# Gate sums in two passes of split values, a first tile in thirds, and squares added on VectorE, in one step of a hybrid decoder

### What does this kernel compute?

```python
def rmsnorm(x, g):
    xf = x * lax.rsqrt(jnp.mean(x * x, axis=-1, keepdims=True) + EPS)
    return xf * g
# gated linear attention: log gates, and keys weighed by the gates of all later tokens
g_log = log_sigmoid(g_low @ W['gla_w_alpha'] + W['gla_b_alpha']) / GLA_TAU
b = cumsum(g_log); ke = k * exp(b[-1] - b); s = exp(b[-1]) * s + ke.T @ v
# SSD: decay between the tokens of a chunk
cum = cumsum(dt * a); decay = exp(where(mask, cum[i] - cum[j], -inf))
# the layer's joints
x = x + merged @ w_mix_out
x = x + attention(rmsnorm(x)) ; x = x + swiglu(rmsnorm(x)) ; y = rmsnorm(x)
```

### What was edited?

- The gate sums take G and its running sum RS split into f32r parts (Gh, Gl, RSh, RSl), and the triangle and the ones in f32r. A sum is two or four one-pass matmuls instead of one or two f32 ones. ScalarE makes the high parts, VectorE the low ones, tile by tile among the log gates; the first two tiles are split once the fifth tile's gates are done. RS is kept for every tile now, so there is one addition more.
- Token tile 0 is loaded, rounded, squared and split in three groups of columns; its squares have three buffers instead of two.
- Before the second, third and last norm, VectorE adds the tiles of squares; the ones matmul follows over one tile (the last norm: over the sum of seven tiles and over the eighth).
- The samples' decays in SSD are one matmul over a masked product made by VectorE, instead of 16.

```diff
+        Gh = at("Gh", "KEA", [P, PT, 512], F32R)
+        Gl = at("Gl", "GA", [P, PT, 512], F32R)
+        RSh = [at(f"RSh{c}", *(("L", [P, 512], F32R, c // 2 * LBUF + 8 + c % 2 * 512) if c < 4 else ("XR", [P, 512], F32R, LBUF + (c - 4) * 512)))
+               for c in range(PT - 1)]
+        RSl = at("RSl", "L", [P, PT - 2, 512], F32R, 4 * LBUF)
...
-        SQP = KEA[:, PRE:PRE + 2 * T].rearrange("p (i n) -> p i n", i=2)
+        SQP = [KEA[:, PRE:PRE + T], KEA[:, PRE + T:PRE + 2 * T], XR[:, 0:T]]
...
-            sp.dma_start(raw(0)[:, 0:DT // 2], first_w[:, 0:DT // 2]).then_inc(S("first_half_in"), 16)
-            load_x(0)
+            for g, (c0, n) in enumerate(GROUPS):
+                sp.dma_start(hX[:, 0, c0:c0 + n], I["xP"][:, 0, c0:c0 + n]).then_inc(first_x[g], 16)
+                if g == 0:
+                    sp.dma_start(raw(0)[:, 0:DT // 2], first_w[:, 0:DT // 2]).then_inc(S("first_half_in"), 16)
...
             for k in range(DT):
-                pe.wait_ge(S("h_lo"), k + 1)
+                if k:
+                    pe.wait_ge(S("h_lo"), k + 3)
...
+                        if k == 0 and name == "lx0":
+                            pe.wait_ge(S("h_lo"), g + 1)
...
-                mm = pe.matmul(out, m_gt[:], G[:, c, fs], start=True, stop=c == PT - 1)
+                pe.matmul(out, m_gt_r[:], Gh[:, c, fs], start=True, stop=False)
+                mm = pe.matmul(out, m_gt_r[:], Gl[:, c, fs], start=False, stop=c == PT - 1)
                 if c < PT - 1:
-                    mm = pe.matmul(out, ones[:], RS[:, c, fs] if c < PT - 2 else G[:, PT - 1, fs], start=False, stop=True)
+                    pe.matmul(out, ones_r[:], RSh[c][:, fs], start=False, stop=False)
+                    mm = pe.matmul(out, ones_r[:], RSl[:, c, fs] if c < PT - 2 else Gl[:, PT - 1, fs], start=False, stop=True)
...
                 begin("sgs")
-                for h in range(SH):
-                    da = DTT[0:LS, 1, PT + 1, h:h + 1].broadcast_to([LS, LS])
-                    mm = pe.matmul(bank("sgs")[0:LS, h * LS:(h + 1) * LS], da, m_le[0:LS, 0:LS], start=True, stop=True)
-                done(mm, "sgs")
+                pe.wait_ge(S("segs"), 1)
+                done(pe.matmul(bank("sgs")[0:LS, 0:SH * LS], ones[0:LS, 0:LS], RMS.rearrange("p h i -> p (h i)"),
+                               start=True, stop=True), "sgs")
...
-            def norm_sum(i, count):
-
-                begin(f"n{i}")
-                for k in range(DT):
-                    pe.wait_ge(S("nsq"), count + k // 2 + 1)
-                    mm = pe.matmul(bank(f"n{i}")[:, 0:NO], ones[:], NSQ[:, k], start=k == 0, stop=k == DT - 1)
-                done(mm, f"n{i}")
...
+            def norm_sum(i):
+                pe.wait_ge(S("norm_acc"), i)
+                total(f"n{i}", [NSQ[:, 0]])
+
+            def last_norm():
+
+                begin("n3")
+                pe.wait_ge(S("norm_acc"), 3)
+                pe.matmul(bank("n3")[:, 0:NO], ones[:], NSQ[:, 0], start=True, stop=False)
+                pe.wait_ge(S("nsq"), 2 * NC4 + DT)
+                done(pe.matmul(bank("n3")[:, 0:NO], ones[:], NSQ[:, DT - 1], start=False, stop=True), "n3")
...
+            def gates_hi(c):
+                act.wait_ge(S("g_full"), PT - c)
+                if c == PT - 1:
+                    act_to(RSh[c - 1][:], G[:, c], ACT.Copy)
+                if c < PT - 2:
+                    act_to(RSh[c][:], RS[:, c], ACT.Copy)
+                act_to(Gh[:, c], G[:, c], ACT.Copy).then_inc(S("g_hi"), 1)
             for c in range(PT - 1, -1, -1):
                 gate_ln(c)
                 if c == PT - 2:
                     copy_out("k1", QK[:, 1, 2:4])
+                if c == 2:
+                    gates_hi(PT - 1)
+                    gates_hi(PT - 2)
                 if c < PT - GA_AHEAD:
                     decays(PT - GA_AHEAD - 1 - c)
+                    gates_hi(c + 2)
+            gates_hi(1)
+            gates_hi(0)
...
+            def tokens_lo(k, cols, count):
+                dve.wait_ge(S("h_hi"), count)
+                dve.wait_ge(S("sq0"), count)
+                stt(Hl[:, k, cols], hX[:, k, cols], PV[:, k, V_NMIX:V_NMIX + 1], Hh[:, k, cols].bitcast(F32), MUL, SUB).then_inc(
+                    S("h_lo"), 1)
+            for g, (c0, n) in enumerate(GROUPS):
+                tokens_lo(0, slice(c0, c0 + n), g + 1)
+                if g == 0:
+                    dve.wait_ge(S("first_hi"), 1)
+                    tt(lo_of("lx0")[:, 0:DT // 2], raw(0)[:, 0:DT // 2], hi_of("lx0")[:, 0:DT // 2].bitcast(F32), SUB).then_inc(
+                        S("first_lo"), 1)
...
+            def gates_lo(c):
+                dve.wait_ge(S("g_hi"), PT - c)
+                if c < PT - 2:
+                    tt(RSl[:, c], RS[:, c], RSh[c][:].bitcast(F32), SUB)
+                link(tt(Gl[:, c], G[:, c], Gh[:, c].bitcast(F32), SUB))
                 dve.sem_inc(S("g"), 1)
...
-            def residual(names, scale, row, width=2):
-
+            def residual(names, scale, row, squares, width=2):
+
+                def add_squares(c):
+
+                    dve.wait_ge(S("nsq"), squares + c + 1)
+                    if c:
+                        link(tt(NSQ[:, 0:width], NSQ[:, 0:width], NSQ[:, width * c:width * c + width], ADD))
                 for c, name in enumerate(names):
+                    if c:
+                        add_squares(c - 1)
+                    if c == DT - 1:
+                        dve.sem_inc(S("norm_acc"), 1)
...
+                if width == 2:
+                    add_squares(NC4 - 1)
+                    link(tt(NSQ[:, 0], NSQ[:, 0], NSQ[:, 1], ADD))
+                    dve.sem_inc(S("norm_acc"), 1)
```

More of the change, by code:

```diff
@@ L213, in plan @@
         unit(f"fd{u}", ("job", f"fd{t}") if k == FT - 1 else ("half", None))
-    jobs += ["fd0", "n3"] + [f"fd{t}" for t in range(1, DT)]
+    jobs += [f"fd{t}" for t in range(DT)] + ["n3"]
     return units, jobs
@@ L271, in build_program @@
         sizes = {"raw": SLOTS * DT * P, "hi": HI_SLOTS * DT * P, "h_lo": DT * T, "h_hi": DT * T, "HTA": 2 * D,
-                 "KEA": PT * 512, "L": 7 * LBUF, "XR": PT * 512, "GA": 4 * D, "MG": DT * NO}
+                 "KEA": PT * 512, "L": 7 * LBUF, "XR": PT * 512, "GA": 4 * D, "MG": DT * NO, "ones": P, "m_gt": P}
         places, end = {}, 0
@@ L315, in build_program @@
         HS = SG[:, 0].rearrange("p h v -> p (h v)").rearrange("p (s f) -> p s f", s=2)
-        ident, ones, m_le, m_gt = (sb(n, [P, P]) for n in ("ident", "ones", "m_le", "m_gt"))
+        ident, m_le = (sb(n, [P, P]) for n in ("ident", "m_le"))
+        ones_f, m_gt_f = (at(f"{n}_f", n, [P, P]) for n in ("ones", "m_gt"))
+        ones_r, m_gt_r = (at(f"{n}_r", n, [P, P], F32R) for n in ("ones", "m_gt"))
+        ones, m_gt = (tile[:].bitcast(F32) for tile in (ones_r, m_gt_r))
+        Gh = at("Gh", "KEA", [P, PT, 512], F32R)
[3 more added lines that the diff above has]
+        RSl = at("RSl", "L", [P, PT - 2, 512], F32R, 4 * LBUF)
         PV = sb("PV", [P, DT, NV])
@@ L423, in build_program @@
         w_in = [S(f"w_in{i}") for i in range(SLOTS)]
+        first_x = [S("xp_in0"), S("first_x1"), S("first_x2")]
         def bank(name):
@@ L558, in select @@
                                         base=base, channel_multiplier=cm))
-            for tile in (ones, m_le, m_gt):
+            for tile in (ones_f, m_le, m_gt_f):
                 link(pool.memset(tile[:], 1.0))
@@ L565, in _ @@
             select(m_le, ALU.is_ge, 0, -1, 1)
-            select(m_gt, ALU.is_ge, -1, 1, -1)
+            select(m_gt_f, ALU.is_ge, -1, 1, -1)
+            pool.tensor_copy(ones_r[:], ones_f[:])
+            link(pool.tensor_copy(m_gt_r[:], m_gt_f[:]))
             link(pool.memset(EPSC[:], EPS))
@@ L1167, in _ @@
                 if c == 0:
-                    norm_sum(1, 0)
+                    norm_sum(1)
             pe.wait_ge(S("kv_back"), 48)
@@ L1191, in _ @@
                 if c == 0:
-                    norm_sum(2, NC4)
+                    norm_sum(2)
                 owned(f"fu{c}", XG)
@@ L1206, in _ @@
                 done(mm, f"fd{t}")
[L1207 to L1211, removed]
+            last_norm()
             assert at_job[0] == len(JOBS)
@@ L1251, in _ @@
             act_to(ST[:, 0:1], ST[:, 0:1], ACT.Copy)
-            act.wait_ge(S("first_half_in"), 16)
-            act_to(hi_of("lx0")[:, 0:DT // 2], raw(0)[:, 0:DT // 2], ACT.Copy).then_inc(S("first_hi"), 1)
             act.wait_ge(S("pv_in"), 16)
-            for k in range(DT):
[L1256 to L1261, removed]
+            for g, (c0, n) in enumerate(GROUPS):
+                cols = slice(c0, c0 + n)
+                act.wait_ge(first_x[g], 16)
+                act_to(Hh[:, 0, cols], hX[:, 0, cols], ACT.Copy, scale=PV[:, 0, V_NMIX:V_NMIX + 1]).then_inc(S("h_hi"), 1)
+                if g == 2:
+                    act_to(hO[:, 0], hX[:, 0, PRE:T], ACT.Copy, scale=PV[:, 0, V_NMIX:V_NMIX + 1])
```

(55 more changed lines are left out.)

### What does the profiler show before the change?

One profiled execution on the slowest core, in us unless ns is written; L12 is line 12 of the kernel. 1 busy time (PEld: TensorE's weight loads), 2 busy tenths in 40 slices (PEclk: granted clock), 3 DMA queues, 4 the chain that ended last, 5 costly groups with the idle time before them and its releaser, 6 DMA issues.

```text
span 828.0 us, 16346 instructions; the slowest of 8 cores (822.3 to 828.0 us)
## 1 busy us (share of the span) xinstructions
PE 800.8 (97%) x5890; PEld 752.6 (91%) x5890; DVE 416.0 (50%) x675; ACT 298.3 (36%) x544; POOL 39.5 (5%) x57
## 2 busy tenths in 40 slices
PE   3998999999999999999999999999999999999996
PEld 3898999999879988899899999999689989999996
DVE  3888788887473273201456666877353111222111
ACT  6747786877984232011323122222030121000100
POOL 1011211111010000000000000000000000000000
PEclk9999999999999999999999999999999999999999
DMA  8723442343502245235332424334969727888884
GB/s 236 242 77 115 141 119 103 99 155 116 166 27 84 85 147 150 70 122 176 111 115 77 136 77 130 101 120 129 316 232 294 247 98 254 269 287 281 285 276 148
DMA packets 39377, 132.68 MB, mean 160 GB/s; under 512 B 6289, under 2 KB 7313, under 8 KB 38786
## 3 DMA queue, kind: packets, MB, share of 16 engines
q1 hardware_dynamic: 35378, 118.75, 44.6%
q0 software_dynamic: 1376, 7.37, 2.7%
q10 hardware_dynamic: 2544, 5.51, 2.1%
HBM read 127.32 MB, written 4.29 MB: 159 GB/s over the span
## 4 chain that ended last, share of the span: by engine, by line
PE 86%; DVE 5%; ACT 3%; DMA 3%; issue 3%; DVEq 0%; SPq 0%; ACTq 0%
PE PS L658 30%; PE PS L644 21%; PE PS L1203 5%; PE PS L796 5%; PE PS L837 5%; PE PS L690 4%; PE PS L711 3%; DMA W<-wch 2%; PE PS L635 2%; PE PS L858 2%; PE PS L747 1%; DVE L L1691 1%; ACT L L1219 1%; DMA hX<-xP 1%; PE PS L1162 1%
## 5 line engine op out<-in xcount | busy, mean ns | idle before, releaser
L644 PE MATMUL PS<-Hh,Wh 128*128 128x344 f32 x392 | 128.2, 327 | 3.6 <-DVE Wl L1694 3.6
L644 PE MATMUL PS<-Hl,Wh 128*128 128x344 f32 x392 | 126.6, 323 | 0.0
L644 PE MATMUL PS<-Hh,Wl 128*128 128x344 f32 x392 | 126.4, 322 | 0.0
L658 PEld LDWEIGHTS PS<-hO,W 128*128 128x128 f32 x1024 | 121.3, 190 | 5.5 <-issue 4.9
L658 PE MATMUL PS<-hO,W 128*128 128x136 f32 x1024 | 124.7, 280 | 0.5 <-DVE RZ L1691 0.5
L658 PE MATMUL PS<-L,W 128*128 128x136 f32 x832 | 97.7, 279 | 0.3 <-DVEq L2196 0.3
L658 PEld LDWEIGHTS PS<-L,W 128*128 128x128 f32 x832 | 97.0, 190 | 0.7 <-issue 0.7
L644 PEld LDWEIGHTS PS<-Hh,Wh 128*128 128x128 f32 x392 | 74.8, 191 | 4.4 <-issue 4.4
L644 PEld LDWEIGHTS PS<-Hl,Wh 128*128 128x128 f32 x392 | 74.8, 191 | 0.0
L644 PEld LDWEIGHTS PS<-Hh,Wl 128*128 128x128 f32 x392 | 74.8, 191 | 0.0
L1219 ACT ACTIVATE L<-PS 128x336 f32<-128x336 f32 (+3 forms) x96 | 32.0, 366 | 53.3 <-PE PS L807 24.4
(11 more groups left out here) (359 smaller groups left out, 1417.2 us busy)
## 6 DMA issues: line engine op xcount, KB each, us to landing
W<-wch SPq DMA_DIRECT2D x211, 512.0 KB, 4.9
hX<-xP SPq DMA_DIRECT2D x8, 516.0 KB, 11.3
XR<-xT ACTq DMA_DIRECT2D x5, 448.0 KB, 3.6
L<-xT ACTq DMA_DIRECT2D x3, 448.0 KB, 3.6
GA<-memT SPq DMA_DIRECT2D x2, 512.0 KB, 19.0
L<-vs POOLq DMA_DIRECT2D x1, 1024.0 KB, 12.2
HA<-kts POOLq DMA_DIRECT2D x1, 1024.0 KB, 16.6
HA<-k_scr POOLq DMA_DIRECT2D x1, 1024.0 KB, 20.5
```

The costliest lines, as they stand in the source:

```text
L644: mm = pe.matmul(bank(f"{name}:{g}")[0:m, 0:n], A[:, k], X[:, k, c0:c0 + n], start=k + p == 0, stop=k == DT - 1 and p == 2)
L658: mm = pe.matmul(bank(job)[:, i * n:(i + 1) * n], raw(u)[:, k], X[:, k], start=k == 0, stop=k == DT - 1)
```

### What were the times without the change?

| | us |
|---|---|
| median of 3 runs (828.64 to 849.12) | 830.23 |
| profiled execution, its own time | 829.61 |
| span in its trace (slowest core; the cores 822.3 to 828.0) | 828.0 |
| TensorE matmuls busy, share of the span | 800.8, 97% |
| VectorE | 416.0, 50% |
| ScalarE | 298.3, 36% |
| TensorE's share of the chain that ended last | 86% |

### What was expected?

TensorE, busy for 97% of the span, was taken to bound the kernel nearly everywhere. Savings of 5.2 + 3.2 + 1.4 + 0.8 + 4 = 14.6 us, less about 1 us for late sums, gave 816 us, range 811 to 824.

### What happened to the run time?

Run time went down by 0.71%.

The kernel after takes 822.94 us (median; before 829.43 in the same session): the ratio is 0.9929, with a 95% interval of 0.9914 to 0.9943. That is 6.5 us less (4.7 to 7.1 by the interval), where 14 us were forecast.

A forecast was written before the change was run, and what follows sets the result against it.

The forecast's parts named there:

- a loss of 0.40 us per step: Later log gates' sums: two f32 matmuls take 0.87 us between steps, four passes 0.47; about 5.2 us saved in all.
- sums that come late: Allowance of about 1 us, taken off the 14.6 us of summed savings.
- The danger named in the prediction: All seven first gate sums wait about 2.6 us for splits, 18 us, and the earlier start is lost: about 838 us.
- the start, counted as 4 us: First tile in thirds: first product near 8 us instead of 13.11 us; 4 us counted of those five.
- the next tiles still come at the pace of loads, ScalarE and VectorE: Limit on the earlier start's gain, for which 4 us of five were counted.
- 3.2 + 1.4 + 0.8 = 5.4 us: Savings: second and third norm sums 1.6 us twice, last norm 1.4 us, SSD's sample decays as one matmul 0.8 us.
- the joints: The norm sums and the samples' decays, forecast at 1.6 us twice, 1.4 us and 0.8 us.

### Why was the prediction wrong?

**The main cause of the outcome.** Making the gate sums in one-pass matmuls was counted as 5.2 us. The matmuls gave it: a step of 24 key products and a sum takes 3.31 instead of 3.71 us. The stage as a whole became 1.0 us longer all the same, 59.2 instead of 58.2 us, because the low parts of the last gate tiles stand in VectorE's queue ahead of two things that TensorE needs sooner: the split of the second key weights and the product that gives back a PSUM bank. TensorE stood idle for 3.6 us there and then did 24 matmuls in 4.59 instead of 2.84 us, most of them at half clock: 3.6 + 1.75 is 5.35 us, as much as the sums had saved. At the end of the stage another 0.6 us went to a shorter wait for a bank; these losses together, about 6 us against 5.2, are most of the 1.0 us by which the stage grew. With the same work and only the order on ScalarE and VectorE changed, the long wait was 0.8 us, the stage took 54.9 us, and the undisturbed cores of the session took 814.9 us where the kernel before took 823.5. With the f32 sums put back there was no such wait, a step took 3.71 us again, and the kernel took 1.2 us less than one that has splits and wait, and 4.3 us more than the reordered one (3.3 less and 1.5 more in the median of the four cores with more clock).

**The step that failed first: that a loss of 0.40 us per step, over twelve sums of two products and two of one, makes 5.2 us of the time.** It was right for TensorE and wrong as a sum for the stage, which came out at -1.0 us. The forecast did look at the split work, but only at the sums that need it ("sums that come late", 1 us). The sums were hardly late. What came late was other work, behind the splits in the same two queues, which needs none of them. The danger named in the prediction, that all seven first sums wait for about 2.6 us each, didn't come; one wait of 3.6 us did.

**The step that failed next: the start, counted as 4 us.** The first product does come earlier, at 7.9 instead of 12.2 us in the median of the cores, as the forecast said. But the first stage's last matmul begins at 36.5 instead of 36.9 us, and the products of the next weights begin at 72.0 instead of 72.2. The third token tile's low part begins at 17.3 us in both kernels, though not for one reason. Before, the squares of that tile waited 0.4 to 0.9 us on every core for one of two buffers; after, with a third buffer, that wait is gone, but ScalarE begins the tile 0.8 us later and on most cores waits for its load (DMA engines busy for 0.99 to 1.00 of the time up to 19 us). That the two come out at the same time looks like chance. An early start can only win the time by which TensorE lagged behind the tiles: from the third tile's low part, at 17.3 + 1.3 us, six tiles at TensorE's own 2.85 us (18 matmuls, at 101 in 16 us) end at 35.7 us, only 1.2 us before the 36.9 of the kernel before. That is the whole room that was there. The forecast wrote that "the next tiles still come at the pace of loads, ScalarE and VectorE", and took off 1 us for it where nearly all had to go. With VectorE's additions of squares left out, which shortens its work up to the last low part by 3.2 us, the stage ended no earlier; with the first tile loaded whole again and two buffers, the next weights' products began at 71.9 us, no later.

**What held.** The squares added on VectorE and the samples' decays in one matmul were counted as 3.2 + 1.4 + 0.8 = 5.4 us. They gave 5.2: 1.6 us each at the second and third norm (1.85 to 0.23 us in the chain, for the second), 1.4 us over the last products (from 42.2 to 40.8 us) and 0.57 at the decays, whose one matmul took 0.31 us where about 0.1 had been assumed. The additions hid behind TensorE's next products, as expected.

**The sum as it came out.** 5.2 from the joints, 0.2 from the start and -1.0 from the gates make 4.4 us, near the 4.5 us by which the median core became faster. That they agree so well is in part luck: these are single executions, and the cores differ by more. By the first key product the median core was 0.3 us behind that of before (234.64 against 234.35 us), the 0.2 us gone again. From the samples' decays to the last matmul the fastest cores took 332.5 instead of 337.2 us, 4.65 us less, which is the two norms and the last products; single cores gained 2.9 to 7.9 us, as some of them, before or after, had half the clock behind the decays or waited for loads of weights. From the start of the last matmul on, every core took about 0.6 us less, for which no run gives a reason. The timed 6.5 us are of the slowest core; in the profile of before that is a core with both, a granted clock of 0.86 from 478 to 490 us and 1.2 us of waits for weights. Why the clock fell there on some cores only stays open.

### What carries over to other kernels?

Work that is moved from the bound engine to another is paid in that engine's queue order, and the bill may come at an instruction that has nothing to do with the moved work: list what stands behind the new instructions in the same queue, and who waits for it, the return of PSUM banks included. Here the split of the weights alone, taken sooner, left a wait of 3.7 us, because the bank still came late; the product that gives back the bank had to move too. And an earlier start is worth no more than the lag that the engine had behind its next inputs; read when the second and third inputs arrive, and what each of them waits for, before counting it.

### What did the runs show of the hardware?

A wait of 3.6 us of TensorE, up to whose end its clock was granted in full (1.00 from 262.0 to 266.5 us), was followed by 24 matmuls at 4.59 instead of 2.84 us, with a granted clock of 0.69 over the next 5.5 us; where the same wait was 0.8 us, they took 3.08, with a granted clock of 1.00. So this wait cost nearly half as much again as its own length. The Trainium skill (TensorE: Matmul & The Clock Gate, section What's actually happening) says that an idle array gets half of the clock's pulses, 1.2 GHz, until it has been busy again; the trace agrees with that, by this wait. The length of a wait alone didn't decide it: a wait of 1.2 us at the beginning of the same stage stands in all cores of both kernels, and the granted clock from 234 to 253 us was 0.91 on the slowest core of before and 1.00 on another, whose stage was 1.5 us shorter.
